# Index scores of a hybrid decoder trunk: GpSimd takes 24 of the 80 weighted additions

## The chip, the cores and the metric

The kernel runs on one core of a Trainium2 chip. Its time is the device time of one execution in microseconds (us), taken as the median of three runs. A separate execution is recorded by the hardware profiler; the rows below come from that one. Engines: PE is TensorE's matmuls and PEld its weight loads, DVE is VectorE, ACT is ScalarE, POOL is GpSimd, SP is SyncE, which issues most DMAs.

## The reference, cut to what matters

A two-layer decoder step over 1024 prompt rows and 64 sample rows. The change lies in the second layer's token indexer, on the prompt side: each query scores every earlier key with 8 small heads of 64 columns, and the 256 best keys are kept.

```python
def indexer_scores(iq, iw, ik):
    s = jax.nn.relu(jnp.einsum('bthd,bsd->bths', iq, ik).astype(jnp.float32))
    return jnp.einsum('bths,bth->bts', s, iw.astype(jnp.float32)) * (IDX_DIM ** -0.5 * IDX_HEADS ** -0.5)
...
        sc = indexer_scores(iqb, iwb, ik)
        adm = key_pos[None, :] <= qpos[:, None]
        sc = jnp.where(adm[None], sc, -jnp.inf)
        _, idx = lax.top_k(sc, topk)
```

## The kernel before

Every engine runs its own hand-written program and they meet at semaphores. Queries are taken in 8 blocks of 128 rows. Blocks 0 and 1 need no scores, since all their keys are kept. Block b has (b + 1) x 128 keys, taken in column pieces of at most 512 (one PSUM bank): blocks 2 and 3 have one piece (384 and 512 wide), blocks 4 to 7 have two (512, and 128, 256, 384, 512). With 8 heads this makes 80 products, listed in `SCORES`. Product m goes three ways through the chip:

- PE multiplies a 64 x 128 slice of `iqT` (the turned index query) with up to 512 columns of `ikT` into PSUM bank (m + 3) % 8 (line 2483). A bank is free again when the relu of product m - 8 is done. Even heads lie in rows 0 to 63 of the array, odd heads in rows 64 to 127.
- ACT takes the relu out of the bank into a slot of a ring of four SBUF tiles, `pring` = `swp`, `tq`, `sqt`, `rbc` (`score_relu`, line 1164). It waits until the addition of product m - 4 has emptied the slot.
- DVE adds slot x weight into the block's score row `sc`: a `tensor_scalar` for head 0 (line 1734), a `scalar_tensor_tensor` for the others (line 1738), each behind the addition before it in the same piece.

When a block's last addition is counted, GpSimd masks the block's diagonal 128 columns in place (`affine_select`, line 886), for blocks 2 to 7 in order. DVE starts the bitwise search for the 256th score when all six are done (count of line 1751).

Ahead of the scores four index query units are multiplied and turned by the rotary tables. A turn f is: DVE multiplies the product with the cosine table (`iq_first`, line 1671), ACT copies the product out with its halves swapped in four pieces (`swap`, line 1123), DVE multiplies by the sine table and adds (`iq_second`, lines 1676 and 1678). The last turn, f = 3, yields heads 6 and 7. Its product lies in banks 0 to 2, and its swap and its cosine product use `swp` and `tq`. Before, all relus stand behind the last swap on ACT and all additions behind the last turn on DVE, as does the regrouping of the query by sample (`iqb`, line 1723). The first twelve products are heads 0 to 5 of blocks 2 and 3.

Behind the last relu ACT and PE go on with the scores of the 64 sample rows (lines 2496, 2504 and 2512 on PE; 1200, 1223 and 1224 on ACT), and then PE starts the first key unit (line 499). DVE's search runs beside that, with ACT counting two of the blocks (line 1171).

Of the kernel before, what the change touches and what calls it, by code (L numbers as in the profile page):

```python
# [35 lines left out]
NBLK = SEQ // CHUNK  # L36
# [9 lines left out]
IH, ID = 8, 64  # L46
# [5 lines left out]
BANK = 512  # L52
# [19 lines left out]
def block_off(b):  # L72

    return P * sum(c + 1 for c in range(2, b))
# [47 lines left out]
def hybrid_trunk(nc, x_prompt, x_sample, cache_k, cache_v, cache_ik, page_table, p_prompt, p_sample,  # L122
# [5 lines left out]
    with ctx:  # L128
        def sem(name):
            return ctx.enter_context(nc.semaphore(name))  # L130
# [38 lines left out]
        rbc = fixed("rbc", [P, TP])  # L169
# [91 lines left out]
        iqT = pl("iqT", [P, IH // 2, TP])  # L261
# [50 lines left out]

        def new_probs(b):
            return rsb[0:NS, 2 + b % 2, 0:NS]
        pring = [swp, tq, sqt, rbc]
        NR = len(pring)
        hring = [sqt, rbc, swp, tq]
        zst = [swp, tq]

# [90 lines left out]
        tt_tr, tt_ev = sem("tt_tr"), sem("tt_ev")  # L410
        iw_tr, iw_ev = sem("iw_tr"), sem("iw_ev")
        sc_mm, sc_re, sc_ad, sc_ok = sem("sc_mm"), sem("sc_re"), sem("sc_ad"), sem("sc_ok")
        ikp = [sem(f"ikp{q}") for q in range(3)]
        ss_ = {n: sem(f"ss_{n}") for n in ("pre", "tr", "ev", "mm", "re", "sum", "wt", "cp", "ok")}
        cs_ok = sem("cs_ok")
# [37 lines left out]
        for n, (b, h) in enumerate(STEPS):  # L453
            if n in TURN:
# [6 lines left out]
        SCORES = ([(b, c, h) for b, c in FRONT for h in range(IH - 2)] +  # L461
                  [(b, c, h) for b, c in FRONT for h in range(IH - 2, IH)] +
                  [(b, c, h) for b in range(4, NBLK) for h in range(IH) for c in range((b + 4) // 4)])
        SCORED = {b: max(m for m, x in enumerate(SCORES) if x[0] == b) + 1 for b in range(2, NBLK)}
        RING = 4

        y_tr, y_ev = sem("y_tr"), sem("y_ev")
        y_st = [sem("y_st0"), sem("y_st1")]
# [327 lines left out]
        def _(pool):  # L796
# [86 lines left out]
            for b in range(2, NBLK):  # L883
                pool.wait_ge(sc_ad, SCORED[b])
# [41 lines left out]
        def _(act):  # L926
# [38 lines left out]
            def split_unit(u):  # L965
                split_hi(act, u % 2, u // 2 + 1, u)
# [176 lines left out]

            roots(0, ID)

            for f in range(IH // 2):
                if f < IH // 2 - 1:
                    split_unit(U_IQ + f + 2)
                act.wait_ge(w_used, U_IQ + f + 1)
# [4 lines left out]
            act.wait_ge(kk_["done"], 1)  # L1154

            def score_relu(m):
                b, c, h = SCORES[m]
                n = min(BANK, (b + 1) * P - c * BANK)
                act.wait_ge(sc_mm, m + 1)
                if m >= RING:  # L1160
                    act.wait_ge(sc_ad, m - RING + 1)
                else:
                    act.wait_ge(iq["add"], 5 if m >= 2 else 4)
                nc.scalar.activation(pring[(m + 2) % RING][:, 0:n], PS[:, (m + 3) % 8, 0:n], ACT.Relu).then_inc(sc_re, 1)

            def pair_counts(thr_n, cnt_n):

# [41 lines left out]
            for m in range(len(SCORES)):  # L1209
                if m == len(SCORES) - 2:  # L1210
                    ikT_evac(0)
                score_relu(m)
# [39 lines left out]
                split_unit(U_V + g + 2)  # L1252

            act.wait_ge(w_used, U_K + 1)
            act.wait_ge(sc_ad, len(SCORES))
# [150 lines left out]
        def _(dve):  # L1406
# [273 lines left out]
            def iq_rotate(f):  # L1680
                iq_first(f)
                iq_second(f)
# [35 lines left out]
            iq_rotate(3)  # L1718
            dve.wait_ge(ss_["pre"], 2)
            dve.wait_ge(iq["add"], 5)  # L1720
            for p in range(2):
                for q in range(2):
                    last = nc.vector.tensor_copy(
                        iqb[ID * p:ID * p + ID, :, 32 * q:32 * q + 32].rearrange("p b (r t) -> p r b t", t=DEC_T),
                        iqT[ID * q:ID * q + ID, :, 0:NS].rearrange("p r (b t) -> p r b t", t=DEC_T))
            last.then_inc(ss_["pre"], 1)

            done = {}
            for m, (b, c, h) in enumerate(SCORES):
                n = min(BANK, (b + 1) * P - c * BANK)  # L1730
                x = sc[:, block_off(b) + c * BANK:block_off(b) + c * BANK + n]
                dve.wait_ge(sc_re, m + 1)
                if h == 0:
                    nc.vector.tensor_scalar(x, pring[(m + 2) % RING][:, 0:n], iwt[:, 1 + b, h:h + 1], None,
                                            ALU.mult).then_inc(sc_ad, 1)
                else:
                    dve.wait_ge(sc_ad, done[b, c])
                    nc.vector.scalar_tensor_tensor(x, pring[(m + 2) % RING][:, 0:n], iwt[:, 1 + b, h:h + 1], x,
                                                   ALU.mult, ALU.add).then_inc(sc_ad, 1)
                done[b, c] = m + 1  # L1740
# [408 lines left out]
        def _(pe):  # L2149
# [320 lines left out]
            for m, (b, c, h) in enumerate(SCORES):  # L2470
                n = min(BANK, (b + 1) * P - c * BANK)
                p0 = ID * (h % 2)
                c0 = tile_cols(1 + b)[0]
                if m >= 8:
                    pe.wait_ge(sc_re, m - 7)
                if m == 4:
                    pe.wait_ge(iw_ev, 1)
                if m == 5:
# [4 lines left out]
                nc.tensor.matmul(PS[:, (m + 3) % 8, 0:n], iqT[p0:p0 + ID, h // 2, c0:c0 + P],  # L2483
                                 ikT[p0:p0 + ID, NS + c * BANK:NS + c * BANK + n], start=True,
                                 stop=True).then_inc(sc_mm, 1)
            def scored(bank):
                pe.wait_ge(sc_re, 1 + max(m for m in range(len(SCORES)) if (m + 3) % 8 == bank))

            def ik_pages(b):
                pe.wait_ge(ikp[b % 3], 16 * NPAGE * (b // 3 + 1))  # L2490
# [316 lines left out]
```

## Time and profile before

| what | value |
| --- | --- |
| median of 3 runs | 1891.24 us (1890.42 to 1893.8) |
| profiled execution | 1889.96 us |
| its span, first to last instruction | 1888.3 us |
| mean granted TensorE clock | 0.983 of full speed |
| busy share PE, DVE, ACT, POOL | 96%, 47%, 42%, 33% |

The shares are averages over stages with different limits: PE's 96% comes mostly from the dense projections. The score stage lies between about 1042 and 1098 us of the span, and what a change in it is worth is read there. In the profile a matmul's end is modelled, so a busy PE is not PE at its peak. A 32-bit product shows as two matmul records.

### The profile page before, as it was taken

How to read it: one execution, taken by the hardware profiler on the slowest of the kernel's cores; microseconds unless marked ns; L12 is line 12 of the kernel's file. 1: busy time of each engine (PE TensorE's matmuls, PEld its weight loads, DVE VectorE, ACT ScalarE, POOL GpSimd, SP SyncE). 2: the span in 40 equal slices, each digit the busy share in tenths (PEclk: the TensorE clock that was granted, in tenths of full speed). 3: DMA queues.
4: the chain of work that ended last, by engine and by line, in shares of the span. 5: the costliest groups of instructions: out<-in, count | busy, mean ns of one | idle time of the engine just before them, and what ended most of it. 6: DMA issues, size and time to landing. Idle time of an engine off the chain costs nothing.

```text
span 1888.3 us, 30009 instructions
## 1 busy us (share of the span) xinstructions
PE 1821.9 (96%) x10858; PEld 1616.9 (86%) x10858; DVE 889.5 (47%) x1647; ACT 796.0 (42%) x1186; POOL 617.8 (33%) x363
## 2 busy tenths in 40 slices
PE   8999999999999999999979989999999999899998
PEld 6889999999888888889969559999987776699997
DVE  3173333332124443142255877688778745612423
ACT  6243333222243333242235775477876554402211
POOL 4353333355444444644422131121121002254221
PEclk9999999999999999999989889999999999899999
DMA  5232222223333223331122110311242005521111
GB/s 195 78 90 78 78 67 78 78 78 89 91 99 89 83 84 89 90 112 45 33 106 80 31 57 23 93 44 58 92 130 63 1 1 207 197 92 43 46 58 48
DMA packets 203063, 150.81 MB, mean 80 GB/s; under 512 B 16626, under 2 KB 188450, under 8 KB 202594
## 3 DMA queue, kind: packets, MB, share of 16 engines
q1 hardware_dynamic: 188482, 127.88, 22.8%
q0 software_dynamic: 4272, 12.38, 2.0%
q10 hardware_dynamic: 10224, 9.46, 1.5%
q8 instruction: 48, 0.79, 0.2%
q14 instruction: 37, 0.30, 0.0%
HBM read 133.24 MB, written 16.43 MB: 79 GB/s over the span
## 4 chain that ended last, share of the span: by engine, by line
PE 88%; DVE 5%; issue 2%; ACT 2%; DMA 1%; POOL 1%; SPq 0%; ACTq 0%; DVEq 0%; POOLq 0%
PE PS L499 60%; PE PS L2217 10%; PE PS L2648 3%; PE PS L2618 3%; PE PS L2358 3%; PE PS L2483 2%; PE PS L2288 2%; PE PS L2664 1%; PE PS L2582 1%; DVE qT L2046 1%; DVE hlo L612 0%; POOL wlo L487 0%; PE PS L2504 0%; PE PS L2684 0%; PE PS L2636 0%
## 5 line engine op out<-in xcount | busy, mean ns | idle before, releaser
L487 POOL TENSOR_TENSOR wlo<-wraw,whi 128x1024 fp32r<-128x1024 f32 x177 | 434.8, 2457 | 752.1 <-ACT whi L482 751.6
L482 ACT ACTIVATE whi<-wraw 128x1024 fp32r<-128x1024 f32 x177 | 187.0, 1056 | 427.6 <-PE PS L499 314.0
L499 PE MATMUL PS<-hhi,whi 128*128 128x364 f32 x1176 | 270.3, 339 | 11.3 <-DVE hlo L612 7.1
L499 PE MATMUL PS<-hlo,whi 128*128 128x364 f32 x1176 | 262.5, 332 | 0.0
L499 PE MATMUL PS<-hhi,wlo 128*128 128x364 f32 x1176 | 261.0, 331 | 0.0
L499 PEld LDWEIGHTS PS<-hhi,whi 128*128 128x128 f32 x1176 | 204.2, 191 | 18.8 <-issue 12.0
L499 PE MATMUL PS<-hhi_g,whi 128*128 128x288 f32 (+1 forms) x768 | 214.5, 333 | 2.2 <-DVE v_raw L1488 1.8
L499 PE MATMUL PS<-hhi_g,wlo 128*128 128x288 f32 (+1 forms) x768 | 210.9, 329 | 0.0
L499 PE MATMUL PS<-hlo_g,whi 128*128 128x288 f32 (+1 forms) x768 | 210.5, 328 | 0.0
L499 PEld LDWEIGHTS PS<-hlo,whi 128*128 128x128 f32 x1176 | 206.9, 190 | 0.0
L499 PEld LDWEIGHTS PS<-hhi,wlo 128*128 128x128 f32 x1176 | 206.7, 190 | 0.0
L499 PEld LDWEIGHTS PS<-hhi_g,whi 128*128 128x128 f32 x768 | 130.2, 189 | 14.9 <-issue 2.3
L499 PEld LDWEIGHTS PS<-hhi_g,wlo 128*128 128x128 f32 x768 | 130.2, 188 | 11.7
L499 PEld LDWEIGHTS PS<-hlo_g,whi 128*128 128x128 f32 x768 | 130.8, 189 | 10.9
L1547 DVE TENSOR_TENSOR t2a<-PS,szt 128x576 f32<-128x576 f32 (+1 forms) x32 | 23.2, 725 | 206.2 <-PE PS L499 206.2
L499 PE MATMUL PS<-yhi,whi 128*128 128x288 f32 (+1 forms) x384 | 106.2, 331 | 0.0
L499 PE MATMUL PS<-ylo,whi 128*128 128x288 f32 (+1 forms) x384 | 105.2, 328 | 0.0
L499 PE MATMUL PS<-yhi,wlo 128*128 128x288 f32 (+1 forms) x384 | 104.9, 328 | 0.0
L1784 DVE TENSOR_SCALAR_CACHE_REDUCE acc<-sc,thr 128x384 bf16<-128x384 f32 (+1 forms) x124 | 100.7, 812 | 4.1
L1090 ACT ACTIVATE sig<-hfb 128x1092 f32<-128x1092 f32 x16 | 17.9, 1118 | 177.0 <-DVE hfb L1599 177.0
L1581 DVE TENSOR_TENSOR xT<-PS,xT 128x576 f32<-128x576 f32 (+1 forms) x16 | 11.6, 725 | 143.0 <-PE PS L499 143.0
L1171 ACT ACTIVATE acc<-sc,thr 128x896 bf16<-128x896 f32 (+1 forms) x62 | 67.8, 1093 | 20.9 <-DVE thr L1770 19.8
(421 smaller groups left out, 3106.6 us busy)
## 6 DMA issues: line engine op xcount, KB each, us to landing
wraw<-in_w_in_a_dram SPq DMA_DIRECT2D x96, 512.0 KB, 3.9
wraw<-in_w_out_a_dram SPq DMA_DIRECT2D x32, 512.0 KB, 4.0
wraw<-in_w_in_b_dram SPq DMA_DIRECT2D x25, 512.0 KB, 3.8
wraw<-in_w_pe_gate_dram SPq DMA_DIRECT2D x16, 512.0 KB, 4.0
kpg<-in_cache_k_dram SPq DMA_DIRECT2D x64, 128.0 KB, 2.9
vpg<-in_cache_v_dram POOLq DMA_DIRECT2D x48, 128.0 KB, 2.9
xs<-xT SPq DMA_DIRECT2D x1, 4368.0 KB, 12.6
xT<-xs SPq DMA_DIRECT2D x1, 4368.0 KB, 13.3
```

The source lines that it names most:

```text
L482: nc.scalar.activation(whi[par][:], wraw[par][:], ACT.Copy).then_inc(w_hi, 1)
L487: nc.gpsimd.tensor_tensor(wlo[par][:], wraw[par][:], whi[par][:].bitcast(F32), ALU.subtract).then_inc(w_lo, 1)
L499: mm = nc.tensor.matmul(o, w[par][:, k, :], r(k, c0, cn), start=first and i == 0 and n == 0, stop=last and i == KD - 1 and n == 2)
L1171: nc.scalar.activation(admp[:, 0:(b + 1) * P], area(b), ACT.Sign, bias=thr[:, b - 2:b - 1], scale=-1.0, accum_out=cnt[:, b - 2:b - 1]).the ...
L1547: nc.vector.tensor_tensor(t2a[:, 0:n].rearrange("p (b n) -> p b n", b=np_), PS[:, 2:2 + np_, 0:h], szt[:, 0:n].rearrange("p (b n) -> p b n ...
L1784: own.link(nc.vector.tensor_scalar(vdmp[:, 0:(b + 1) * P], area(b), thr[:, b - 2:b - 1], None, ALU.is_lt, ALU.add, accum_out=cnt[:, b - 2: ...
L2217: mm = nc.tensor.matmul(out, x, w, start=k == 0 and i == 0, stop=k == KD - 1 and i == len(products) - 1)
L2288: mm = nc.tensor.matmul(PS[:, 4, c * P:(c + 1) * P], vs[:, c * P:(c + 1) * P], wsT[:, bass.ds(i, 1), :].rearrange("p o t -> p (o t)"), sta ...
L2358: mm = nc.tensor.matmul(PS[:, EB + m, 0:NC3], w[:, k, :], r[:, k, m * NC3:(m + 1) * NC3], start=k == 0 and n == 0, stop=k == 1 and n == 2)
L2483: nc.tensor.matmul(PS[:, (m + 3) % 8, 0:n], iqT[p0:p0 + ID, h // 2, c0:c0 + P], ikT[p0:p0 + ID, NS + c * BANK:NS + c * BANK + n], start=Tr ...
L2618: mm = nc.tensor.matmul(PS[:, logit_bank(n) + a // BANK, 0:m], qT[:, h, c0:c0 + P], kT[:, h // REP, NS + a:NS + a + m], start=True, stop=True)
L2648: mm = nc.tensor.matmul(PS[:, 6 + i % 2, q * DH:(q + 1) * DH], PTs[:, k, q, :], vtok[:, 1 + k, g * DH:(g + 1) * DH], start=k == 0, stop=k ...
```

## The change

1. The second pieces of blocks 4, 5 and 6 (128, 256 and 384 columns, 24 products) are weighted and added by GpSimd. It has no instruction that does both here: for each product it multiplies the slot in place by the weight broadcast along the columns, waits for itself, and adds the slot to the score row; head 0 is one multiplication straight into the row. A new semaphore `sc_pa` counts these. The remaining 56 additions stay on DVE.
2. The ring is split: DVE's products use the two halves of `sqt` and `rbc`, GpSimd's those of `swp` and `tq`, four slots each. ACT waits for the counter of the ring that product m uses. ACT still goes through one list in order.
3. `with_pool` makes a new list: heads 0 to 5 of blocks 2 and 3 first, then from product 12 on about two DVE products for each GpSimd product, with block 6's second piece first, then block 5's, then block 4's; the two pieces of block 7 are DVE's.
4. GpSimd's masks come in the order 6, 2, 3, 5, 4, 7, those of 6, 5 and 4 behind its own additions.
5. The first four relus (`AHEAD`) go ahead of the last swap on ACT, and the first four additions between `iq_first(3)` and `iq_second(3)` on DVE. The first nine products use banks 3 to 7 alone, so that PE waits for the last swap only at product 13, where it was product 5.
6. The regrouping by sample moves on DVE from behind the last turn to just ahead of the first addition of block 6.

```diff
-        pring = [swp, tq, sqt, rbc]
...
+        SCORES = with_pool([(b, c, h) for b, c in FRONT for h in range(IH - 2)])
+        POOL_ADDS = [x for x in SCORES if x[1] == 1 and x[0] < NBLK - 1]
+        DVE_ADDS = [x for x in SCORES if x not in POOL_ADDS]
...
+        AHEAD = 4
+        SCORE_BANK = [3 + m % 5 if m < 5 + AHEAD else (m + 3) % 8 for m in range(len(SCORES))]
+
+        def score_slot(m):
+
+            if SCORES[m] in POOL_ADDS:
+                i = POOL_ADDS.index(SCORES[m])
+                return (swp, tq)[i % 2][:, i % RING // 2 * BANK:], sc_pa, i
+            i = DVE_ADDS.index(SCORES[m])
+            return (sqt, rbc)[i % 2][:, i % RING // 2 * BANK:], sc_ad, i
...
+            def pool_adds(b):
+
+                n = (b + 1) * P - BANK
+                x = sc[:, block_off(b) + BANK:block_off(b + 1)]
+                for h in range(IH):
+                    m = SCORES.index((b, 1, h))
+                    slot, _, i = score_slot(m)
+                    pool.wait_ge(sc_re, m + 1)
+                    w = iwt[:, 1 + b, h:h + 1].broadcast_to((P, n))
+                    if h == 0:
+                        nc.gpsimd.tensor_tensor(x, slot[:, 0:n], w, ALU.mult).then_inc(sc_pa, 1)
+                    else:
+                        own.link(nc.gpsimd.tensor_tensor(slot[:, 0:n], slot[:, 0:n], w, ALU.mult))
+                        pool.wait_ge(sc_pa, i)
+                        nc.gpsimd.tensor_tensor(x, x, slot[:, 0:n], ALU.add).then_inc(sc_pa, 1)
+
+            for b in (6, 2, 3, 5, 4, 7):
...
             for f in range(IH // 2):
                 if f < IH // 2 - 1:
                     split_unit(U_IQ + f + 2)
+                else:
+                    act.wait_ge(kk_["done"], 1)
+                    for m in range(AHEAD):
+                        score_relu(m)
...
+            iq_first(3)
+            for m in range(AHEAD):
+                score_add(m)
+            iq_second(3)
+            for m in range(AHEAD, len(SCORES)):
+                if SCORES[m] == (6, 0, 0):
+                    iq_by_sample()
+                if SCORES[m] in DVE_ADDS:
+                    score_add(m)
```

## Rows read from the trace of the kernel before

**Rows 1.** The page: its span, and the chain that ended last by engine.
```profile
span 1888.3 us, 30009 instructions
...
PE 88%; DVE 5%; issue 2%; ACT 2%; DMA 1%; POOL 1%; SPq 0%; ACTq 0%; DVEq 0%; POOLq 0%
```

**Rows 2.** Busy time by stretch: PE, PEld, DVE, ACT, POOL; then PEclk, DMA share, GB/s.
```profile
1063.00:1070.00 7.00, 7.00 (x30) 5.28 (x30) 7.00 (x16) 5.70 (x16) 0.40 (x1) 0.67 0.15 33
1070.00:1080.00 10.00, 10.00 (x43) 5.71 (x43) 10.00 (x22) 8.93 (x21) 1.98 (x2) 1.00 0.14 30
```

**Rows 3.** Timeline, three DVE additions in a row: start us, us, engine, line.
```profile
1083.96 0.74 DVE L1738 SCALAR_TENSOR_TENSOR sc<-swp,iwt,sc 128x512 f32<-128x512 f32 x1
...
1084.62 0.61 DVE L1738 SCALAR_TENSOR_TENSOR sc<-tq,iwt,sc 128x384 f32<-128x384 f32 x1
...
1085.15 0.75 DVE L1738 SCALAR_TENSOR_TENSOR sc<-sqt,iwt,sc 128x512 f32<-128x512 f32 x1
```

**Rows 4.** Groups by shape, DVE, 1041 to 1098 us: busy us, mean ns, idle.
```profile
L1738 DVE SCALAR_TENSOR_TENSOR sc<-swp,iwt,sc 128x512 f32<-128x512 f32 x18 | 13.4, 745 | 0.1
...
L1738 DVE SCALAR_TENSOR_TENSOR sc<-rbc,iwt,sc 128x384 f32<-128x384 f32 x6 | 3.7, 615 | 0.3
...
L1734 DVE TENSOR_SCALAR sc<-sqt,iwt 128x512 f32<-128x512 f32 x4 | 1.9, 478 | 0.0
L1738 DVE SCALAR_TENSOR_TENSOR sc<-tq,iwt,sc 128x256 f32<-128x256 f32 x4 | 1.9, 475 | 0.0
...
L1738 DVE SCALAR_TENSOR_TENSOR sc<-tq,iwt,sc 128x128 f32<-128x128 f32 x4 | 1.4, 338 | 0.0
```

**Rows 5.** Timeline of the front of the stage, ACT and DVE.
```profile
1043.57 4.32 ACT L1123 ACTIVATE swp<-PS 32x1092 f32<-32x1092 f32 x4 [8.45 <-DVE tq L1671]
...
1049.25 1.30 DVE L1678 TENSOR_TENSOR iqT<-tq,swp 128x1092 f32<-128x1092 f32 x1
...
1050.65 1.19 DVE L1723 COPY iqb<-iqT 64x256 f32<-64x256 f32 x4
...
1051.87 0.42 DVE L1734 TENSOR_SCALAR sc<-sqt,iwt 128x384 f32<-128x384 f32 x1
...
1056.40 0.75 DVE L1738 SCALAR_TENSOR_TENSOR sc<-tq,iwt,sc 128x512 f32<-128x512 f32 x1
...
1057.26 0.75 DVE L1738 SCALAR_TENSOR_TENSOR sc<-sqt,iwt,sc 128x512 f32<-128x512 f32 x1
```

**Rows 6.** Timeline, three places where DVE and GpSimd meet.
```profile
786.04 1.35 DVE L546 SCALAR_TENSOR_TENSOR hlo<-xT,gains,hhi 128x1092 fp32r<-128x1092 f32 x1
786.64 3.01 POOL L487 TENSOR_TENSOR wlo<-wraw,whi 128x1024 fp32r<-128x1024 f32 x1 [3.14 <-ACT whi L482]
...
1212.40 2.41 POOL L487 TENSOR_TENSOR wlo<-wraw,whi 128x1024 fp32r<-128x1024 f32 x1 [8.40 <-ACT whi L482]
1212.71 3.25 DVE L1658 SCALAR_TENSOR_TENSOR qT<-tq,swp 128x1092 f32 x1
...
1078.69 19.14 POOL L886 TENSOR_SCALAR_AFFINE_SELECT sc<-sc 128x128 f32<-128x128 f32 x1 [7.43 <-DVE sc L1738]
...
1096.93 0.75 DVE L1738 SCALAR_TENSOR_TENSOR sc<-tq,iwt,sc 128x512 f32<-128x512 f32 x1
```

**Rows 7.** Timeline, GpSimd's other two-input instructions, with DVE idle beside them.
```profile
789.61 1.03 POOL L823 TENSOR_TENSOR rbc<-xT 128x512 f32<-128x512 f32 x1
790.72 1.29 POOL L824 TENSOR_TENSOR acc<-acc,rbc 128x512 f32<-128x512 f32 x1
...
858.91 0.74 POOL L861 TENSOR_TENSOR pelo<-peraw,pehi 128x256 fp32r<-128x256 f32 x1
```

**Rows 8.** Timeline, the last relu and what follows it.
```profile
1095.87 0.61 ACT L1164 ACTIVATE tq<-PS 128x512 f32<-128x512 f32 x1
...
1111.25 1.04 ACT L1171 ACTIVATE acc<-sc,thr 128x896 bf16<-128x896 f32 x1
...
1121.73 0.87 PE L499 MATMUL PS<-hhi,whi 128*128 128x364 f32 x3
```

More of the change, by code:

```diff
@@ L314, in new_probs @@
             return rsb[0:NS, 2 + b % 2, 0:NS]
-        pring = [swp, tq, sqt, rbc]
-        NR = len(pring)
+        NR = 4
         hring = [sqt, rbc, swp, tq]
@@ L460, in hybrid_trunk, with with_pool @@
         FRONT = ((2, 0), (3, 0))
[L461 to L464, printed above, removed]
         RING = 4
+        def with_pool(first):
+            rest = {x: [h for h in range(IH) if (*x, h) not in first]
+                    for x in [(b, 0) for b in range(2, NBLK)] + [(b, 1) for b in range(4, NBLK)][::-1]}
+            out = list(first)
+            while any(rest.values()):
+                own_adds = [x for x in rest if rest[x] and not (x[1] == 1 and x[0] < NBLK - 1)]
+                others = [x for x in rest if rest[x] and x not in own_adds]
+                left = [sum(len(rest[x]) for x in part) for part in (own_adds, others)]
+                turn = others if 2 * left[1] > left[0] else own_adds
+                fits = [x for x in turn if rest[x][0] % 2 != out[-1][2] % 2]
+                x = (fits if turn is own_adds and fits else turn)[0]
+                out.append((*x, rest[x].pop(0)))
+            return out
+        SCORES = with_pool([(b, c, h) for b, c in FRONT for h in range(IH - 2)])
+        POOL_ADDS = [x for x in SCORES if x[1] == 1 and x[0] < NBLK - 1]
+        DVE_ADDS = [x for x in SCORES if x not in POOL_ADDS]
+        SCORED = {b: max(i for i, x in enumerate(DVE_ADDS) if x[0] == b) + 1 for b in range(2, NBLK)}
+        POOL_SCORED = {b: max(i for i, x in enumerate(POOL_ADDS) if x[0] == b) + 1 for b in range(4, NBLK - 1)}
+        AHEAD = 4
[6 more added lines that the diff above has]
+            return (sqt, rbc)[i % 2][:, i % RING // 2 * BANK:], sc_ad, i
         y_tr, y_ev = sem("y_tr"), sem("y_ev")
@@ L882, in _ @@
                                     base=0, pattern=[[-1, P]], channel_multiplier=1).then_inc(cs_ok, 1)
-            for b in range(2, NBLK):
-                pool.wait_ge(sc_ad, SCORED[b])
+            def pool_adds(b):
[13 more added lines that the diff above has]
+            for b in (6, 2, 3, 5, 4, 7):
+                if b in POOL_SCORED:
+                    pool_adds(b)
+                    pool.wait_ge(sc_pa, POOL_SCORED[b])
+                else:
+                    pool.wait_ge(sc_ad, SCORED[b])
                 d = slice(block_off(b) + b * P, block_off(b) + (b + 1) * P)
@@ L1144, in _, with score_relu @@
             roots(0, ID)
+            def score_relu(m):
+                b, c, h = SCORES[m]
+                n = min(BANK, (b + 1) * P - c * BANK)
+                slot, added, i = score_slot(m)
+                act.wait_ge(sc_mm, m + 1)
+                if i >= RING:
+                    act.wait_ge(added, i - RING + 1)
+                elif added is sc_pa:
+                    act.wait_ge(iq["add"], 5)
+                nc.scalar.activation(slot[:, 0:n], PS[:, SCORE_BANK[m], 0:n], ACT.Relu).then_inc(sc_re, 1)
             for f in range(IH // 2):
@@ L1148, in _ @@
                     split_unit(U_IQ + f + 2)
+                else:
+                    act.wait_ge(kk_["done"], 1)
+                    for m in range(AHEAD):
+                        score_relu(m)
                 act.wait_ge(w_used, U_IQ + f + 1)
@@ L1153, in _ @@
                 swap(iq_swap[f], (U_IQ + f) % 2, ID // 2, None).then_inc(iq["swa"], 1)
[L1154 to L1164, printed above, removed]
             def pair_counts(thr_n, cnt_n):
@@ L1207, in sample_weights @@
                 nc.scalar.activation(sbT[:].rearrange("p b n -> p (b n)"), PS[0:NS, 6, :], ACT.Relu).then_inc(ss_["wt"], 1)
-            for m in range(len(SCORES)):
+            for m in range(AHEAD, len(SCORES)):
                 if m == len(SCORES) - 2:
@@ L1254, in _ @@
             act.wait_ge(w_used, U_K + 1)
-            act.wait_ge(sc_ad, len(SCORES))
+            act.wait_ge(sc_ad, len(DVE_ADDS))
+            act.wait_ge(sc_pa, len(POOL_ADDS))
             nc.scalar.activation(as3(sqt[:]), slot3(U_K % 2), ACT.Square).then_inc(kk_["swa"], 1)
@@ L1717, in _, with iq_by_sample, score_add @@
             last.then_inc(ss_["pre"], 1)
[L1718 to L1729, printed above, removed]
+            def iq_by_sample():
+                dve.wait_ge(ss_["pre"], 2)
+                dve.wait_ge(iq["add"], 5)
+                for p in range(2):
+                    for q in range(2):
+                        last = nc.vector.tensor_copy(
+                            iqb[ID * p:ID * p + ID, :, 32 * q:32 * q + 32].rearrange("p b (r t) -> p r b t", t=DEC_T),
+                            iqT[ID * q:ID * q + ID, :, 0:NS].rearrange("p r (b t) -> p r b t", t=DEC_T))
+                last.then_inc(ss_["pre"], 1)
+            def score_add(m):
+                b, c, h = SCORES[m]
                 n = min(BANK, (b + 1) * P - c * BANK)
+                slot, _, i = score_slot(m)
                 x = sc[:, block_off(b) + c * BANK:block_off(b) + c * BANK + n]
@@ L2473, in _ @@
                 c0 = tile_cols(1 + b)[0]
-                if m >= 8:
-                    pe.wait_ge(sc_re, m - 7)
+                if m >= 5:
+                    before = [i for i in range(m) if SCORE_BANK[i] == SCORE_BANK[m]]
+                    if before:
+                        pe.wait_ge(sc_re, before[-1] + 1)
                 if m == 4:
                     pe.wait_ge(iw_ev, 1)
-                if m == 5:
+                if m == SCORE_BANK.index(0):
                     pe.wait_ge(iq["swa"], 6)
@@ L2486, in scored @@
             def scored(bank):
-                pe.wait_ge(sc_re, 1 + max(m for m in range(len(SCORES)) if (m + 3) % 8 == bank))
+                pe.wait_ge(sc_re, 1 + max(m for m in range(len(SCORES)) if SCORE_BANK[m] == bank))
             def ik_pages(b):
```

12 lines of the change are left out of this document (6 added, 6 removed).

## The prediction

> **What bounds the kernel now.** I read the page first: the chain that ended last is PE for 88% of the span [rows 1], but that is mostly the dense projections. The busy times by stretch show the score stage to be different: from 1063 to 1080 us DVE is busy in every microsecond, ACT in eight or nine of ten, and PE, which also reads full, is busy by records whose ends are modelled and runs up to eight banks ahead [rows 2]. The timeline says what DVE's pace is: additions of alternating pieces start 0.66 us (512 columns) and 0.53 us (384) apart, each before the last has ended [rows 3]. So the stage goes at DVE's pace, without gaps. The groups give each width's price [rows 4]; a duration less about 0.085 us is the pace. Only the front is different: behind the last turn the additions of one piece wait for each other, 512 columns every 0.86 us [rows 5].
>
> Last I looked at where DVE and GpSimd meet, since the change puts both on the same tiles [rows 6]. A GpSimd subtraction that starts inside a DVE instruction with two SBUF inputs takes 3.01 us where the same one takes 2.41: it ends 2.26 us after DVE's end, at 787.39. The other way round, a DVE addition of 1092 columns, 1.30 us by itself [rows 5], takes 3.25 us when GpSimd has begun just before it, and ends 1.15 us after GpSimd's end at 1214.81. So one waits for the other, whole instruction by whole instruction, and about 0.15 us of the waiting one's start is hidden. The third pair is the strongest: a mask of 128 columns starts at 1078.69 and takes 19.14 us, to 1097.83. DVE's additions of blocks 6 and 7, 32 of them, run without a gap in that time, and the last ends at 1097.68. GpSimd got nothing until DVE paused.
>
> The Trainium skill has the rule for it ("SBUF — State Buffer", section on the two sides of SBUF): a GpSimd instruction and a DVE instruction with two SBUF inputs take a shared port pair as an exclusive lock, whichever starts first, for the whole instruction. It speaks against this change; the trace agrees on the exclusion, but by the rule alone GpSimd would have waited for one addition, and its row shows 32.
>
> **The front.** The last swap waits for four relus more. The first product starts at 1042.05 and a relu of 384 columns takes 0.49 us, so the swap of 4.32 us starts at about 1044.9 in place of 1043.57 [rows 5], 1.3 us later, and DVE's last turn ends at about 1051.9 in place of 1050.55. By then four additions are done in time in which DVE stood waiting for the swap, and the regrouping of 1.19 us has moved on. So DVE goes on at 1052 with the fifth addition, where before it began at 1051.87 with the first: 2.5 to 3 us gained, 1.2 of them paid back later. The additional banks let PE make nine products ahead of the swap, not five; nobody waits for them, since the relus behind the swap are held by DVE's additions, so I cost them at nothing. If that cover goes, it is one product, about 1 us.
>
> Relus 8 to 11 wait for additions 4 to 7, so product 12, GpSimd's first, gets its relu at about 1055.4, and GpSimd starts at about 1056. DVE has then done 9 of its 56 additions.
>
> **The 24 additions on DVE.** They are taken off: 8 each of 128, 256 and 384 columns at a pace of 0.26, 0.39 and 0.53 us [rows 3, 4], 9.4 us in all.
>
> **The 45 instructions on GpSimd.** They are added: 24 multiplications and 21 additions, each with two SBUF inputs. An addition of 512 columns takes 1.29 us and a two-input one of 256 takes 0.74 [rows 7], so 2.14 ns a column and 0.19 us: 1.02, 0.74 and 0.47 us for the three widths. The trace has no multiplication by a broadcast weight. A square, with one tile on both inputs, takes 1.03 us for 512 [rows 7], about 1.65 ns a column: 0.82, 0.61 and 0.39. I take the price of two different operands, as it has two, and keep the other as the lower end. That makes 8 x 2.23 + 7 x 2.23 = 33.4 us (low end 30.2), and 0.08 us for the wait on itself, as between square and addition [rows 7].
>
> **Where they lie.** If the two engines worked side by side, GpSimd's 33 us would fit beside DVE. By rows 6 they don't: DVE's additions, its product for head 0 (0.48 us for 512, faster than one column a pace [rows 4]; I count it as excluded too) and GpSimd's instructions come one after the other. The list gives two DVE additions to each GpSimd product. Take one such turn: GpSimd multiplies and adds, DVE does two 512-column additions, 0.75 + 0.66 us. The two changes of hand hide 0.15 us each.
> - 384 columns: 2 x 1.02 + 0.08 + 1.41 - 0.30 = 3.23 us
> - 256: 2 x 0.74 + 0.08 + 1.41 - 0.30 = 2.67 us
> - 128: 2 x 0.47 + 0.08 + 1.41 - 0.30 = 2.13 us
>
> Eight of each are 64.2 us. Off that come three GpSimd additions that head 0 doesn't have (2.2), five DVE head-0 products at 0.48 (1.4) and one addition (47 are left, not 48: 0.7). To it come the regrouping (1.2) and four masks between (0.15 each over the hand change, 0.6). The sum is 61.7 us, so GpSimd's last addition ends at about 1056 + 61.7 = 1117.7, against 1097.7 for the last addition before.
>
> **What the end of the kernel sees.** PE and ACT go on to the sample scores behind the last relu, which ended at 1096.48 [rows 8]. In the new list four GpSimd products can be open when it is taken: four of 128 columns (4 x 1.0 us) and about three DVE additions, some 6 us. The last relu then ends at about 1111.7, 15.2 us later. The search starts 4 to 5 us later against ACT than before. Its first count on ACT stands at 1111.25, 15 us behind the last relu [rows 8], which covers that; without this cover it would cost up to 5 us more. The key unit at 1121.73 moves with the relu. New semaphore waits are queued ahead of nothing else: the next weight split on GpSimd needs ACT's split, which is behind the relus too. No DMA hangs on GpSimd's queue here, and SP's page loads only get more time.
>
> Forecast: 1889.96 + 15.2 = 1905.2 for the profiled kind of execution. That stood 1.3 us under the median of the runs, so 1906.5.
>
> **Bounds.** Low: squares' price for the multiplications (-3.2), and DVE and GpSimd change hands at every GpSimd instruction, 21 times more, at 0.30 each (-6.3). The Trainium skill's rule, read as taking turns, would give this end. It puts the last relu 9.5 us earlier: 1897. High: nothing hidden at a change of hand (+7.2) and half the DVE additions behind their own piece's, which adds 0.2 us [rows 3, 5] to each of 24 (+4.8): 1918.5.
>
> **Rivals.**
> - *The exclusion doesn't hold for these shapes, or only for the first part of an instruction* (chance 0.14). Then GpSimd is the longest engine: 33.4 us and 45 waits of 0.08 end at 1056 + 37 = 1093; the last relu, four products of 1.0 us earlier, at 1089 in place of 1096.5: 1884. For it speaks that no row has a weight broadcast, nor these widths; against it all three pairs of rows 6. It decides when more than about 19 of GpSimd's 33 us run beside additions of DVE, since 15.2 us are to be won back and 3.8 more make a gain of 0.2%.
> - *Loss and gain cancel* (0.09): some 15 us of GpSimd's 33 (11 to 19) run side by side with DVE, say because DVE often waits for relus while GpSimd works: 1891, from 1887.5 to 1895. It is less likely than it looks, since the list keeps up to four products of each engine ready, so that one of the two nearly always wants the tiles.
> - *The change doesn't do what it says*: every GpSimd product is behind a semaphore that gates the masks and the ring; I see no case where the additions are not made there, and give it no chance.
>
> **How the numbers follow.** The forecast has 0.77, with its own range of 1897 to 1918.5. The range of 8 in 10 takes in the cancelling case and leaves out the fast one: 1889 to 1919. A measurement of this kernel can tell about 0.2%, 3.8 us, from no change. Faster by more: 0.14, the first rival. Within: 0.09. Slower by more: 0.77, the forecast.
>
> **What would show it.** Right: GpSimd additions of 384 columns that take well over 1.02 us, or DVE additions well over 0.75 us, each ending a fixed time after the other engine's; DVE with gaps in the stage and no longer full; a stage of about 75 us in place of 56; the last relu near 1112. Wrong: GpSimd's 45 instructions at a mean of 0.74 us while DVE's stay at 0.75 beside them. Wrong in another way: relus that wait for PE (its granted clock averaged 0.67 from 1063 to 1070 [rows 2], and the new stage uses it less; there DVE was the full engine all the same), or a search that starts so late that ACT's first count waits for it.

## The result, and the profile after

The change makes the kernel slower: 1900.99 us (median, 1898.76 to 1904.26) against 1891.64 (1890.42 to 1893.8), a ratio of 1.005 with a 95% interval of 1.0037 to 1.0064. The profiled execution took 1898.76 us, 8.8 more than that of before.

The page of after, span and chain, beside [rows 1]:

```profile
span 1897.1 us, 30026 instructions
...
PE 87%; DVE 5%; issue 3%; ACT 3%; DMA 1%; POOL 1%; SPq 0%; ACTq 0%; DVEq 0%; POOLq 0%
```

The page alone tells little. The score stage does. I measure it from the first score product on PE (1042.05 us before, 1043.62 after) to the first product of the key unit:

```profile
1129.36 1.28 PE L525 MATMUL PS<-hhi,whi 128*128 128x364 f32 x3
```

Before, this stood at 1121.73 [rows 8]. So the stage is 85.7 us long where it was 79.7: 6.1 of the 8.8 us. About 0.9 of the 6.1 are not the change's scores but TensorE's clock in the last four sample products (shown with the table below). Another 1.6 lie ahead of it, in code that the change leaves alone, and 1.2 behind it. The 1.6 come and go between profiles of kernels with that same code (below the stage starts anywhere from 1041.9 to 1044.0). From here on I compare lengths from the profiles, and medians beside them.

Busy time by stretch of after (PE, PEld, DVE, ACT, POOL, then PEclk, DMA share, GB/s), to be read against [rows 2]:

```profile
1070.00:1080.00 10.00, 9.06 (x29) 4.42 (x26) 10.00 (x10) 6.38 (x15) 9.62 (x11) 0.86 0.14 30
```

DVE still reads full, but it gets through 10 instructions in 10 us where it did 22, and GpSimd through 11 beside it. "Busy" counts the waiting inside an instruction. The groups by shape show the same as a price (DVE and GpSimd, 1040 to 1112 us: busy us, mean ns, idle before):

```profile
L1791 DVE SCALAR_TENSOR_TENSOR sc<-sqt,iwt,sc 128x512 f32<-128x512 f32 x23 | 22.3, 967 | 0.9
L1791 DVE SCALAR_TENSOR_TENSOR sc<-rbc,iwt,sc 128x512 f32<-128x512 f32 x19 | 20.0, 1053 | 0.6
...
L923 POOL TENSOR_TENSOR sc<-sc,tq 128x384 f32<-128x384 f32 x4 | 5.2, 1290 | 0.3
L1788 DVE TENSOR_SCALAR sc<-rbc,iwt 128x512 f32<-128x512 f32 x5 | 5.0, 992 | 0.0
L921 POOL TENSOR_TENSOR tq<-tq,iwt 128x384 f32<-128x384 f32 x4 | 4.6, 1140 | 0.0
```

Against [rows 4], DVE's addition of 512 columns goes from 745 to 967 and 1053 ns, and its product for head 0 from 478 to 992.

How the two take turns stands in the timeline (start, duration, engine, line):

```profile
1070.48 1.48 DVE L1791 SCALAR_TENSOR_TENSOR sc<-rbc,iwt,sc 128x512 f32<-128x512 f32 x1
...
1071.38 1.27 POOL L921 TENSOR_TENSOR swp<-swp,iwt 128x384 f32<-128x384 f32 x1
...
1071.88 1.31 DVE L1791 SCALAR_TENSOR_TENSOR sc<-sqt,iwt,sc 128x512 f32<-128x512 f32 x1
...
1072.73 1.32 POOL L923 TENSOR_TENSOR sc<-sc,swp 128x384 f32<-128x384 f32 x1
1073.12 1.48 DVE L1791 SCALAR_TENSOR_TENSOR sc<-rbc,iwt,sc 128x512 f32<-128x512 f32 x1
```

Read the ends. DVE's first ends at 1071.96; GpSimd's multiplication, begun inside it, at 1072.65; DVE's next at 1073.19; GpSimd's addition at 1074.05; DVE's third at 1074.60. They alternate at every instruction, and from end to end it takes 0.69, 0.54, 0.86 and 0.55 us: one turn of 2.64 us, with two DVE additions and one GpSimd product in it.

### The profile page after: what moved, and what is told of

It reads as the page before. It is cut to its first block, busy times and chain, and to the rows that moved or that the text cites. A ratio compares the mean times of both kernels' runs of the same rounds, so it can differ in the third digit from the quotient of the medians.

```text
span 1897.1 us, 30026 instructions
## 1 busy us (share of the span) xinstructions
PE 1823.3 (96%) x10858; PEld 1616.7 (85%) x10858; DVE 897.9 (47%) x1623; ACT 796.0 (42%) x1186; POOL 643.6 (34%) x408
## 3 DMA queue, kind: packets, MB, share of 16 engines
q1 hardware_dynamic: 188482, 127.88, 22.6%
## 4 chain that ended last, share of the span: by engine, by line
PE 87%; DVE 5%; issue 3%; ACT 3%; DMA 1%; POOL 1%; SPq 0%; ACTq 0%; DVEq 0%; POOLq 0%
PE PS L525 59%; PE PS L2277 10%; PE PS L2710 3%; PE PS L2680 3%; PE PS L2418 3%; PE PS L2348 2%; PE PS L2726 1%; PE PS L2545 1%; PE PS L2644 1%; DVE sc L1791 1%; DVE qT L2106 1%; DVE hlo L638 0%; POOL wlo L513 0%; PE PS L2746 0%; PE PS L2698 0%
## 5 line engine op out<-in xcount | busy, mean ns | idle before, releaser
L508 ACT ACTIVATE whi<-wraw 128x1024 fp32r<-128x1024 f32 x177 | 187.0, 1056 | 430.2 <-PE PS L525 316.8
L525 PE MATMUL PS<-ylo,whi 128*128 128x288 f32 (+1 forms) x384 | 105.1, 327 | 0.0
L2680 PE MATMUL PS<-kT,qT 128*128 128x512 f32 (+3 forms) x192 | 73.8, 494 | 3.2 <-DVE amx L2044 1.9
```

The source lines that it names most:

```text
L508: nc.scalar.activation(whi[par][:], wraw[par][:], ACT.Copy).then_inc(w_hi, 1)
L525: mm = nc.tensor.matmul(o, w[par][:, k, :], r(k, c0, cn), start=first and i == 0 and n == 0, stop=last and i == KD - 1 and n == 2)
L2680: mm = nc.tensor.matmul(PS[:, logit_bank(n) + a // BANK, 0:m], qT[:, h, c0:c0 + P], kT[:, h // REP, NS + a:NS + a + m], start=True, stop=True)
```

## The experiments

The table has every run: the median, its ratio to the kernel before (each against runs of before taken with it, medians 1891.4 to 1891.7) with the 95% interval, and two lengths from the profile. The first is the stage, to the first product of the key unit. The second ends at the start of the last four sample products, ahead of which PE stands 2.23 us for ACT in every profile. Those four take 1.97 us in after, at a granted clock of 0.50 (the lower level, 1.2 GHz), and 1.08 in e2_no_front, at 1.00 (2.4 GHz). The rows, after first:

```profile
1127.46 1.97 PE L2574 MATMUL PS<-rels,sbw 64*64 64x512 f32 x4 [2.23 <-ACT rels L1274]
```

and e2_no_front:

```profile
1127.31 1.08 PE L2574 MATMUL PS<-rels,sbw 64*64 64x512 f32 x4 [2.23 <-ACT rels L1274]
```

So the first length holds up to 0.9 us of clock that has nothing to do with the scores, in after, e1, e3, e4, both e6 and a little of e7. Differences below are those of the second length, unless the stage is named.

| kernel | median us | ratio | stage us | to the last four sample products, us |
|---|---|---|---|---|
| before | 1891.64 | | 79.7 | 78.67 |
| after | 1900.99 | 1.005 [1.0037, 1.0064] | 85.7 | 83.84 |
| e1_front_alone | 1888.79 | 0.9982 [0.9973, 0.9991] | 77.7 | 75.91 |
| e2_no_front | 1902.41 | 1.0056 [1.004, 1.0071] | 86.4 | 85.36 |
| e3_list_all_dve | 1891.12 | 1.0 [0.9991, 1.0009] | 79.2 | 77.29 |
| e4_psum_slots | 1893.32 | 1.0009 [0.9997, 1.0021] | 78.2 | 76.39 |
| e5_psum_no_pool | 1894.76 | 1.0017 [1.0008, 1.0027] | 82.8 | 81.75 |
| e6_block6_only | 1902.55 | 1.0057 [1.0042, 1.0073] | 90.9 | 89.40 |
| e6_block4_only | 1900.0 | 1.004 [1.0024, 1.0055] | 87.9 | 86.18 |
| e7_psum_late | 1889.2 | 0.9989 [0.998, 0.9998] | 76.3 | 75.11 |
| e8_block6_same_list | 1894.33 | 1.0015 [1.0006, 1.0025] | 83.0 | 81.94 |
| e8_block4_same_list | 1888.83 | 0.9986 [0.9977, 0.9995] | 76.3 | 75.29 |
| e9_psum_middle | 1886.48 | 0.9977 [0.9968, 0.9985] | 74.9 | 73.94 |

Where median and stage disagree by more than 2 us (after, e2, e4), something outside the stage takes part; the last section shows it for e4 and e2. All edits are against the kernel after; in e1, e3, e5, both e6 and e8_block4 the order of GpSimd's masks changes with its share.

**The parts one by one.** The change has three: the front, the new order of the products with its slots, and the 24 additions on GpSimd.

*e1_front_alone* keeps the front and gives everything else back:

```diff
-        SCORES = with_pool([(b, c, h) for b, c in FRONT for h in range(IH - 2)])
-        POOL_ADDS = [x for x in SCORES if x[1] == 1 and x[0] < NBLK - 1]
+        SCORES = ([(b, c, h) for b, c in FRONT for h in range(IH - 2)] +
...
+        POOL_ADDS = []
```

> Undoes the GpSimd part and the new list, keeps the front: four relus and additions ahead of the last turn, five banks at first, regrouping moved, four half-tile slots. All 80 additions are DVE's, in the list of before. Exclusion theory (DVE and GpSimd wait for each other, whole instruction by whole instruction, and that is what the change pays for): the front is worth about 2.5 us, so 1889 us, the last relu near 1094 us. Rival (the front itself costs, by the later swap and the relus it holds up): 1892 us or more.

It is 2.8 us shorter than before, the median 2.85. The front is a gain by itself.

*e2_no_front* leaves the front out of after:

```diff
-        AHEAD = 4
+        AHEAD = 0
```

> The changed kernel with no relus and additions ahead of the last turn (AHEAD = 0, banks (m + 3) % 8 as before). Exclusion theory: the stage loses the front's 2.5 us and is otherwise unchanged, 1903 to 1904 us. Rival (the front costs): 1899 us or less.

It grows by 1.5 us over after, not by 2.5: the expectation is missed in size. The last relu ends 62.8 us into the stage in place of 61.3, and from it to the last four sample products it is 22.6 us in both, so all of the 1.5 arrives. The stage shows only 0.6 of it, since after has the lower clock in those four products and e2 has not.

*e3_list_all_dve* keeps the front, the order and the slots, and puts the 24 additions back on DVE:

```diff
-        POOL_ADDS = [x for x in SCORES if x[1] == 1 and x[0] < NBLK - 1]
+        POOL_ADDS = []
```

> The changed kernel's list, slots and front, but the 24 additions go back to DVE; masks in the order in which blocks are completed. Exclusion theory: DVE is full again at 0.66, 0.53, 0.39 and 0.26 us an addition, 1889 us, as with the front alone. Rival (the new list and the relus' single order through it are what costs): 1897 us or more, with DVE waiting for relus.

The stage is 79.2 us, and the median is 2 us above the 1889 expected: the order costs 1.4 against e1. So of the 5.2 us between before and after (78.67 to 83.84), the front is -2.8, the order +1.4, and the 24 additions on GpSimd +6.6.

**Is it the exclusion?** If GpSimd costs time because it and DVE keep each other off SBUF, the cost must go when DVE reads one of its two inputs from elsewhere, with all of GpSimd's work left in place. *e4_psum_slots* does that: ACT writes the relu back into its PSUM bank, and DVE reads it there. A bank is then free only after the addition (`bank_read` is that wait), and ACT no longer waits for DVE's ring.

```diff
-            return (sqt, rbc)[i % 2][:, i % RING // 2 * BANK:], sc_ad, i
+            return PS[:, SCORE_BANK[m], :], sc_ad, i
...
-                if i >= RING:
+                if added is sc_pa and i >= RING:
...
-                        pe.wait_ge(sc_re, before[-1] + 1)
+                        bank_read(before[-1])
```

> The changed kernel, but for DVE's products ACT writes the relu back into the PSUM bank and DVE reads it there, so that DVE's additions have one SBUF input and not two; PE waits for the addition before it reuses such a bank. GpSimd's instructions are unchanged. Exclusion theory: the two engines run side by side; GpSimd's multiplications go down to 0.82, 0.61 and 0.39 us and its additions to 1.02, 0.74 and 0.47, DVE's stay at about 0.75 to 0.8; a turn takes about 2.0, 1.5 and 1.4 us in place of 2.64, 2.15 and 1.66, some 9 us less in all: 1890 to 1893 us. Rival (GpSimd's own speed, its semaphores or PE's low clock set the pace): GpSimd's instructions as long as in the changed kernel, 1900 us.

Groups by shape of e4, same stretch and columns as above:

```profile
L1791 DVE SCALAR_TENSOR_TENSOR sc<-PS,iwt,sc 128x512 f32<-128x512 f32 x42 | 29.9, 746 | 5.0 <-ACT PS L1201 3.5
...
L1788 DVE TENSOR_SCALAR sc<-PS,iwt 128x512 f32<-128x512 f32 x6 | 4.5, 744 | 0.1
...
L923 POOL TENSOR_TENSOR sc<-sc,tq 128x384 f32<-128x384 f32 x4 | 4.0, 998 | 0.3
L921 POOL TENSOR_TENSOR tq<-tq,iwt 128x384 f32<-128x384 f32 x4 | 3.3, 828 | 0.0
...
L923 POOL TENSOR_TENSOR sc<-sc,tq 128x256 f32<-128x256 f32 x4 | 2.9, 726 | 0.3
L921 POOL TENSOR_TENSOR tq<-tq,iwt 128x256 f32<-128x256 f32 x4 | 2.5, 622 | 0.0
...
L923 POOL TENSOR_TENSOR sc<-sc,tq 128x128 f32<-128x128 f32 x4 | 1.8, 454 | 0.3
L921 POOL TENSOR_TENSOR tq<-tq,iwt 128x128 f32<-128x128 f32 x4 | 1.6, 399 | 4.3 <-ACT tq L1201 4.3
```

All 42 DVE additions of 512 columns are back at 746 ns, and GpSimd's instructions take 998 and 828 ns where they took 1290 and 1140. Both engines run the same operations on the same `sc` at the same time; DVE's second SBUF input is gone, and with it ACT's wait for DVE's ring, which would not make a GpSimd instruction shorter. This is the experiment that shows the exclusion, and it gives GpSimd's own prices. The Trainium skill ("SBUF — State Buffer", section "Who interferes with whom") says that a DVE instruction with at most one SBUF input, outside the two-port modes, doesn't contend with GpSimd; the 746 ns agree.

The gain of 7.5 us on after is less than the 9 expected. The banks are now held longer, which is at least part of it. At the front PE waits for them (timeline, in brackets the idle time before and what ended it):

```profile
1053.70 2.92 PE L2551 MATMUL PS<-ikT,iqT 64*128 64x512 f32 x5 [6.12 <-DVE sc L1788]
```

*e5_psum_no_pool* has e4's banks, the old order, and all additions on DVE (the edits of e1 and e4 together).

> The front, the list of before, all 80 additions on DVE, each reading the relu from PSUM (ACT writes it back into the bank), nothing on GpSimd but the masks. The stage is taken from the first score product to the first key product (79.7 us before, 85.7 with the change, 77.7 with the front alone, 78.2 with PSUM slots and GpSimd's 24). If GpSimd's 24 additions are worth what DVE is spared once the exclusion is gone (9.4 us less some waits for PE), this is at least 4 us longer than with them: 82 us or more. If they are worth nothing even then, since another engine sets the pace, the two are within 1 us: 77.5 to 79 us.

Its stage is 82.8 us, and it is 5.4 longer than e4: without the exclusion GpSimd's share is a gain of 5.4 us, with it a loss of 6.6 (after against e3). The order differs between e4 and e5, which was worth 1.4 in the other direction. The 5.4 hold for DVE reading PSUM everywhere, where e5 itself is 5.8 longer than e1, which has the same order and slots in SBUF.

*e7_psum_late* uses the banks as slots only from product 12 on:

```diff
+        FRONT_M = 12
...
-            return (sqt, rbc)[i % 2][:, i % RING // 2 * BANK:], sc_ad, i
+            return (sqt, rbc)[i % 2][:, i % RING // 2 * BANK:] if m < FRONT_M else PS[:, SCORE_BANK[m], :], sc_ad, i
```

> The changed kernel with PSUM slots for DVE's products from product 12 on; the first twelve keep their SBUF slots, since no GpSimd addition runs beside them and PE stood still for 6.1 us there, waiting for banks that DVE had not read. Exclusion theory: GpSimd and DVE side by side as with all PSUM slots, and PE no longer held at the front: the stage 75 to 77 us in place of 78.2, 1887 to 1889 us. If PE's wait for banks only moves back, 78 us and 1891.

The stage is 76.3 us, inside the expectation, and 1.3 us of e4's time come back.

*e9_psum_middle* also puts the last eight products back into SBUF:

```diff
+        IN_SBUF = {*range(12), *range(72, 80)}
...
-            return (sqt, rbc)[i % 2][:, i % RING // 2 * BANK:], sc_ad, i
+            return (sqt, rbc)[i % 2][:, i % RING // 2 * BANK:] if m in IN_SBUF else PS[:, SCORE_BANK[m], :], sc_ad, i
```

> The changed kernel with PSUM slots for DVE's products 14 to 71 only; the first twelve and the last ones (72 to 79) keep SBUF slots, so that the banks which PE needs for the sample scores are free at the relu and not at DVE's addition. Exclusion theory: the last few GpSimd instructions of 128 columns exclude DVE again, a few tenths, and PE starts the sample scores up to 1 us earlier: stage 75.5 to 76.5 us where products 14 to 79 in PSUM took 76.3; 1888 to 1889 us. If the sample scores are held by something else, 76.3 or more.

The stage is 74.9 us, shorter than expected, and the median 1886.48 us, the fastest kernel here: 5.2 us under before and 14.5 under after, with GpSimd's work unchanged. Against e7 it gains 1.2 us. Of its DVE additions those from PSUM hold their own price, and the few from SBUF that meet GpSimd don't:

```profile
L1792 DVE SCALAR_TENSOR_TENSOR sc<-PS,iwt,sc 128x512 f32<-128x512 f32 x32 | 22.4, 744 | 2.3 <-ACT PS L1202 1.8
L1792 DVE SCALAR_TENSOR_TENSOR sc<-rbc,iwt,sc 128x512 f32<-128x512 f32 x6 | 5.2, 861 | 1.3 <-ACT rbc L1202 0.7
```

**Does the width matter?** *e6_block6_only* and *e6_block4_only* were to leave GpSimd one piece, of 384 or of 128 columns, and let the list be planned anew:

```diff
-                own_adds = [x for x in rest if rest[x] and not (x[1] == 1 and x[0] < NBLK - 1)]
+                own_adds = [x for x in rest if rest[x] and not (x[1] == 1 and x[0] in (6,))]
...
-        POOL_ADDS = [x for x in SCORES if x[1] == 1 and x[0] < NBLK - 1]
+        POOL_ADDS = [x for x in SCORES if x[1] == 1 and x[0] in (6,)]
```

(with 4 in place of 6 in the second).

> The changed kernel with only block 6's second piece on GpSimd (8 products of 384 columns); the planner orders the list for these. Exclusion theory: a turn of two DVE additions and one GpSimd product of 384 takes 2.64 us, the three additions on DVE take 1.85 (2 x 0.66 + 0.53), so 8 x 0.79 = 6.3 us more than the front alone (77.7): 84 us for the stage. Rival (what costs is putting GpSimd into the relus' list at all, whatever the width): as much as with block 4's piece in its place.

> The same with only block 4's second piece on GpSimd (8 products of 128 columns). Exclusion theory: a turn takes 1.68 us, the three additions on DVE 1.58 (2 x 0.66 + 0.26), so 8 x 0.1 = 0.8 us more than the front alone (77.7): 78.5 us for the stage, 5 to 6 us less than with block 6's piece. Rival: the same as with block 6's piece.

Both came out longer than after, 90.9 and 87.9 us, and tell nothing about width. Planned anew, the list puts the additions of one piece in a row, each waiting for the last (0.86 us a start, as in [rows 5], in place of 0.66), and GpSimd's piece at the very end: its first product starts at 1092.8 and 1092.1 us. The edit had changed the order as well.

*e8_block6_same_list* and *e8_block4_same_list* keep the list of after and change which additions GpSimd has:

```diff
-        POOL_ADDS = [x for x in SCORES if x[1] == 1 and x[0] < NBLK - 1]
+        POOL_ADDS = [x for x in SCORES if x[1] == 1 and x[0] in (6,)]
```

(again with 4 in place of 6 in the second).

> The changed kernel with its list and front unchanged, only block 6's second piece (8 products of 384 columns) on GpSimd, block 4's and 5's on DVE. The list that the planner made for fewer products put one piece's additions in a row and so changed two things at once; this one changes one. Stage from the first score product to the first key product: 79.1 us with all additions on DVE in this list, 85.7 with all 24 on GpSimd. Exclusion theory: a turn with 384 columns on GpSimd takes 2.64 us, on DVE 1.85, so up to 8 x 0.79 = 6.3 us more: 83 to 85.4 us. Rival (a fixed cost of having GpSimd in the list, or of each hand-over, whatever the width): the same as with block 4's piece, about 81 to 82.

> The same list, only block 4's second piece (8 products of 128 columns) on GpSimd. Exclusion theory: a turn takes 1.68 us, on DVE 1.58, so 0.8 us more than 79.1: 79.5 to 80 us. Rival: the same as with block 6's piece, about 81 to 82.

Block 6's piece alone gives a stage of 83.0 us. It is 4.7 over e3, so eight products of 384 columns make up more than half of the 6.6. Block 4's alone gives 76.3 and is 2.0 *under* e3, which missed the expectation. DVE is spared 8 x 0.26 = 2.1 us, and GpSimd's part takes nothing back: at the end of the stage two DVE additions of 512 columns and one of 128 took 1.78 us in e3 (from 1091.04 to 1092.82), and with the 128 columns on GpSimd the two take 1.72 in e8_block4 (1091.70 to 1093.42). A GpSimd instruction of 128 columns fits into what DVE's additions lose there anyway by waiting for one another. The two runs differ in more than the width: block 6's piece comes where DVE's additions of different pieces start 0.66 us apart in e3, block 4's mostly where those of one piece start 0.86 apart. That 384 columns would not fit at the end of the stage either is not shown. The timeline of e8_block4 around GpSimd's first product:

```profile
1083.78 5.01 POOL L919 TENSOR_TENSOR sc<-swp,iwt 128x128 f32<-128x128 f32 x1 [19.96 <-ACT swp L1201]
...
1086.47 0.74 DVE L1791 SCALAR_TENSOR_TENSOR sc<-rbc,iwt,sc 128x512 f32<-128x512 f32 x1
1087.13 0.74 DVE L1791 SCALAR_TENSOR_TENSOR sc<-sqt,iwt,sc 128x512 f32<-128x512 f32 x1
1087.79 0.74 DVE L1791 SCALAR_TENSOR_TENSOR sc<-rbc,iwt,sc 128x512 f32<-128x512 f32 x1
1088.64 0.75 DVE L1791 SCALAR_TENSOR_TENSOR sc<-sqt,iwt,sc 128x512 f32<-128x512 f32 x1
...
1092.80 0.83 POOL L923 TENSOR_TENSOR sc<-sc,tq 128x128 f32<-128x128 f32 x1
```

An instruction of 0.40 us (its price in e4) takes 5.01. While DVE's additions start 0.66 us apart here, each before the last has ended, GpSimd gets nothing. At 1088.53 one ends, the next starts only at 1088.64, and GpSimd's ends at 1088.79. It is the starvation of the mask in [rows 6], now with its end in sight.

## Why the prediction came out as it did

The forecast was 1906.5 us, slower, in a range of 1889 to 1919. Measured are 1901.0 and slower by 0.5%. The mechanism is the one forecast; two sizes were off in opposite directions. That the figure came so near is in part luck: GpSimd's end was put 13.3 us too late, and with that alone set right the same sum gives 1893.2 us, too near to no change to tell. An error of 4.9 us the other way, in the tail, brings it back to 1898.1.

**What bounds the stage: right, but two of its signs were wrong.** DVE was full before, and it reads full after (10.00 of 10 us). The prediction expected gaps on DVE; the waiting lies inside the instructions instead, which count as busy. It also expected about 75 us in place of 56 from the first product to the last addition; it is 62.3 to GpSimd's last (1043.62 to 1105.95), by the sizes below.

**The front: right at the relu.** Timeline of after, ACT and DVE; 1.57 us come off each time for the later start of the stage:

```profile
1046.29 4.32 ACT L1169 ACTIVATE swp<-PS 32x1092 f32<-32x1092 f32 x4
...
1053.19 0.61 DVE L1791 SCALAR_TENSOR_TENSOR sc<-sqt,iwt,sc 128x384 f32<-128x384 f32 x1
...
1057.71 1.31 POOL L919 TENSOR_TENSOR sc<-swp,iwt 128x384 f32<-128x384 f32 x1 [21.38 <-ACT swp L1201]
```

The swap starts at 1044.7 (forecast 1044.9), DVE goes on at 1051.6 (1052), and GpSimd starts at 1056.1 (1056). The net gain of 1.3 to 1.8 us that the prediction expected is 1.5 at the last relu of e1 (52.9 us behind the first product, 54.4 before). It grows to 2.8 behind it, where before has a wait of ACT for PE of 1.31 us among the sample scores (at 1104.12) that e1 does not have; this the prediction did not see. That PE's extra banks cost nothing fits: one relu waits 0.95 us for PE (at 1056.65), and DVE's additions go on 0.86 us apart beside it. e4 shows what a bank that is not free costs there, 6.12 us of PE standing.

**Exclusion, the step on which the sign rested: right**, and shown by e4. The rival in which it doesn't hold is out, and so is the one in which loss and gain cancel: the 24 additions cost 6.6 us. Head 0's product was rightly counted as excluded (478 to 992 ns). The regrouping was not, and should have been: its four copies take 2.8 us, where the sum had 1.2.

**The price of the multiplication: too high.** I took that of two different operands, 1.02, 0.74 and 0.47 us. Undisturbed in e4 it is 0.83, 0.62 and 0.40, which is the price of the square in [rows 7], kept as the lower end (0.82, 0.61, 0.39). The additions' price was right (1.00, 0.73, 0.45). Over 24 multiplications that is 8 x (0.19 + 0.12 + 0.07) = 3.0 us. No run here shows that GpSimd lacks a single instruction for both steps, as the description of the change says.

**The changes of hand: too few, and this is the step that failed most.** I had GpSimd do its two instructions in one go and DVE its two additions in one go, two changes of 0.15 us each a turn, 3.23 us for 384 columns. They alternate at every instruction, so there are four changes. Summed from the undisturbed durations, 0.83 + 1.00 + 2 x 0.75 = 3.33 us; measured are 2.64; so 0.69 are hidden, 0.17 a change. The same 0.69 gives 0.62 + 0.73 + 1.49 - 0.69 = 2.15 for 256 columns and 0.40 + 0.45 + 1.49 - 0.69 = 1.65 for 128. Four rows of after, each the first addition of a turn and that of the next, say 2.16 and 1.66:

```profile
1090.03 1.21 DVE L1791 SCALAR_TENSOR_TENSOR sc<-rbc,iwt,sc 128x512 f32<-128x512 f32 x1
...
1092.19 1.21 DVE L1791 SCALAR_TENSOR_TENSOR sc<-rbc,iwt,sc 128x512 f32<-128x512 f32 x1
...
1095.63 0.94 DVE L1791 SCALAR_TENSOR_TENSOR sc<-rbc,iwt,sc 128x512 f32<-128x512 f32 x1
...
1097.29 0.94 DVE L1791 SCALAR_TENSOR_TENSOR sc<-rbc,iwt,sc 128x512 f32<-128x512 f32 x1
```

The forecast had 2.67 and 2.13. Over 24 products this is 64.2 - 8 x (2.64 + 2.15 + 1.65) = 12.7 us, with the price of the multiplication in it. The lower bound did have them alternate at every instruction, but took 0.30 off for each of 21 additions of GpSimd (6.3); 0.39 for each of 24 products are 9.4.

From its first instruction (1057.71) to the end of its last addition (1105.95) GpSimd takes 48.2 us in place of 61.7. Less 1.57 it is done at 1104.4, 13.3 us ahead of the forecast, which is beyond the lower bound's 9.5.

**The tail: too long a head start.** I let the last relu come 6 us ahead of GpSimd's end, by four open GpSimd products. The end of the stage in after (ACT, GpSimd, DVE):

```profile
1104.27 0.60 ACT L1201 ACTIVATE rbc<-PS 128x512 f32<-128x512 f32 x1
...
1105.12 0.83 POOL L923 TENSOR_TENSOR sc<-sc,tq 128x128 f32<-128x128 f32 x1
1105.74 0.76 DVE L1791 SCALAR_TENSOR_TENSOR sc<-rbc,iwt,sc 128x512 f32<-128x512 f32 x1
```

The last relu ends at 1104.87, 1.1 us ahead of GpSimd's last addition and 1.6 ahead of DVE's. The relus of DVE's products go at the pace of DVE's ring (the groups put most of ACT's idle time ahead of them down to DVE's additions), and DVE finishes with GpSimd; that GpSimd could have had four products open was no help. So GpSimd was put 13.3 us too late, and the relu 4.9 too far ahead of it: the relu comes 8.4 us earlier than forecast, which is inside the lower bound again.

**What the end sees: right in kind.** From last relu to key unit it is 24.5 us (25.2 before): 1.7 less to the last four sample products, and 0.9 more in them, at the lower clock. ACT's first count of the search stands 13.1 us behind the last relu (14.8 before): the later search hid, as expected. For the profiled execution the sum closes: 1905.2 forecast, -8.4 for the relu, +1.6 ahead of the stage, -0.8 from relu to key unit, +1.2 behind it, 1898.8.

## What to carry over

Before moving part of an elementwise load from DVE to GpSimd, look for one place in the trace where the two meet on SBUF: if one's end hangs on the other's, add up both engines' own times as one queue, less the little that each change of hand hides. The move then pays only where GpSimd's instructions fit into time that DVE loses anyway, as in e8_block4. Taking DVE's second input from PSUM removed the exclusion here (746 ns beside a busy GpSimd), at the price of banks held longer, so use it where no producer waits for a bank: that turned 9 us of loss into 5 of gain. When an experiment drops part of a planner's work, fix its order first. And before a difference of 1 us between two profiles is explained, compare the granted clock at both ends of the stretch: 0.9 us of the stage was that.

## What the runs showed of the hardware that was not expected

**One for one, or not at all.** When both engines wait, they alternate at each instruction with 0.17 us hidden at each change (2.64, 2.16 and 1.66 us a turn). Yet in e8_block4 GpSimd waited 5.01 us through a row of overlapping DVE additions and got in at the first gap of 0.11 us, after which they alternated. In after, too, its first instruction got in at such a gap (1058.34 to 1058.45). What decides, once they alternate, that DVE's next addition no longer overlaps GpSimd out, no run here separates.

**DVE's one-input instructions.** The product for head 0 reads one SBUF tile and still waits for GpSimd (478 to 992 ns in after); from PSUM it takes 744 ns, beside GpSimd in e4 and without it in e5, so there it isn't disturbed. The regrouping copies take 286 ns each without GpSimd beside them (e3) and 702 with it, in e4 still 606:

```profile
L1775 DVE COPY iqb<-iqT 64x256 f32<-64x256 f32 x4 | 2.4, 606 | 0.0
```

The Trainium skill ("SBUF — State Buffer", section "Who interferes with whom") lists copy and `tensor_scalar` among the operations that can enter a two-port mode and so can contend; these numbers agree.

**TensorE's clock, far from the change.** In e4's profile the query units behind the stage take 105.1 us, where they take 100.2 before and 100.4 after. Busy time of one stretch there (PE, PEld, DVE, ACT, POOL, then PEclk, DMA share, GB/s), e4 first:

```profile
1230.00:1235.00 5.00, 5.00 (x20) 5.00 (x19) 1.43 (x7) 0.41 (x2) 0.00 (x0) 0.50 0.38 105
```

and the kernel before at the same work:

```profile
1232.00:1237.00 5.00, 5.00 (x34) 5.00 (x34) 3.66 (x11) 1.29 (x3) 0.00 (x0) 1.00 0.38 105
```

The granted clock is 0.50, the lower level (1.2 GHz), where it is 1.00 (2.4 GHz), and PE gets through 20 matmuls in place of 34. Just before, PE had paused for ACT's swap, 1.11 us in e4 and 1.08 in after, whose clock stays at 1.00. The row of e4:

```profile
1225.84 0.81 PE L2651 MATMUL PS<-ones,sqt 128*64 128x1 f32 x6 [1.11 <-ACT swp L1169]
```

and of after:

```profile
1234.69 0.81 PE L2644 MATMUL PS<-ones,sqt 128*64 128x1 f32 x6 [1.08 <-ACT swp L1169]
```

The kernel before pauses 0.82 us there and stays at 1.00; e2 pauses 1.32 and falls to 0.50, and its units take 105.4 us. So a pause is there with the fall and without it, and what decides is not shown. It costs some 5 us and fits e4's times, which lie in two groups: 1889.5 to 1891.3 us with a mean granted clock of 0.984 or 0.985, and 1895.3 to 1897.5 with 0.980 or 0.981. This is why I trust the profile's lengths before the median there. That it also spread after's times (1898.76 to 1904.26, with mean granted clocks from 0.982 down to 0.979) is likely but not shown: after's only trace doesn't have it.
